# Norms, output product, residual and second norm as one pipeline by token tile; masks in the scan; late cached values in the keys' buffers

**Profiler page.** One profiled execution on the slowest core, in us unless ns is written; L12 is line 12 of the kernel. 1 busy time (PEld: TensorE's weight loads), 2 busy tenths in 40 slices (PEclk: granted clock), 3 DMA queues, 4 the chain that ended last, 5 costly groups with the idle time before them and its releaser, 6 DMA issues. The chain is left out here.

```text
span 2264.2 us, 28784 instructions
## 1 busy us (share of the span) xinstructions
PE 2027.6 (90%) x10595; PEld 1610.4 (71%) x10595; DVE 1391.7 (61%) x2519; ACT 697.1 (31%) x883; POOL 651.7 (29%) x467
## 2 busy tenths in 40 slices
PE   4999675748478999999999999998999999999996
PEld 2985442434177878888888887886888888888884
DVE  3312354822264897877796797744866666666664
ACT  2000201730202335534534543452323232222321
POOL 0000112000002466645645655652322222212220
PEclk8999776869789999999999999999999999999998
DMA  6323634143112458957965975889988888888881
GB/s 241 132 51 4 229 115 150 75 150 104 65 56 71 140 180 297 345 163 253 344 211 184 339 282 162 310 311 346 363 297 289 283 299 281 294 287 284 299 279 56
DMA packets 217295, 488.20 MB, mean 216 GB/s; under 512 B 31272, under 2 KB 99368, under 8 KB 212464
## 3 DMA queue, kind: packets, MB, share of 16 engines
q1 hardware_dynamic: 177600, 319.13, 43.1%
q0 software_dynamic: 36864, 134.23, 16.4%
q10 hardware_dynamic: 2736, 33.60, 3.7%
HBM read 410.07 MB, written 76.57 MB: 215 GB/s over the span
## 5 line engine op out<-in xcount | busy, mean ns | idle before, releaser
L1579 PE MATMUL experts_ps<-h2h,u_high 128*128 128x512 f32 x1024 | 408.6, 399 | 5.8 <-POOL u_low L359 5.6
L359 POOL TENSOR_TENSOR u_low<-u_raw,u_high 128x1024 fp32r<-128x1024 f32 x128 | 321.5, 2512 | 316.8 <-ACT u_high L1649 190.7
L1605 PE MATMUL experts_ps<-s_vh,s_ah 128*128 128x512 f32 x1024 | 399.4, 390 | 8.4 <-DVE s_al L1851 8.4
L1579 PE MATMUL experts_ps<-h2h,u_low 128*128 128x512 f32 x1024 | 400.3, 391 | 0.0
L1579 PE MATMUL experts_ps<-h2l,u_high 128*128 128x512 f32 x1024 | 399.4, 390 | 0.0
L1605 PE MATMUL experts_ps<-s_vh,s_al 128*128 128x512 f32 x1024 | 399.3, 390 | 0.0
L1605 PE MATMUL experts_ps<-s_vl,s_ah 128*128 128x512 f32 x1024 | 399.1, 390 | 0.0
L1466 POOL DMA_INDIRECT gather_rows<-in_v_tab,expert_index x128 | 156.6, 1224 | 524.9 <-DVE u_raw L1860 501.3
L1849 DVE TENSOR_TENSOR s_vl<-s_vr,s_vh 128x1024 fp32r<-128x1024 f32 x128 | 156.8, 1225 | 209.8 <-ACT s_vh L1673 209.8
L1673 ACT CAST s_vh<-s_vr 128x1024 fp32r<-128x1024 f32 x128 | 135.0, 1055 | 463.4 <-PE experts_ps L1605 446.2
L1605 PEld LDWEIGHTS experts_ps<-s_vh,s_ah 128*128 128x128 f32 x1024 | 192.8, 188 | 48.9 <-issue 8.8
(11 more groups left out here) (328 smaller groups left out, 2605.1 us busy)
## 6 DMA issues: line engine op xcount, KB each, us to landing
u_raw<-in_uT SPq DMA_DIRECT2D x128, 512.0 KB
s_vr<-in_v_tab SPq DMA_DIRECT2D x128, 512.0 KB, 5.4
scratch_HG<-s_ar SPq DMA_DIRECT2D x128, 256.0 KB
scratch_G<-token_gates ACTq DMA_DIRECT2D x16, 2048.0 KB
s_ar<-scratch_HG SPq DMA_DIRECT2D x128, 256.0 KB
token_gates<-scratch_G SPq DMA_DIRECT2D x32, 1024.0 KB, 10.4
wa<-in_w_ada SPq DMA_DIRECT2D x12, 2048.0 KB, 9.0
past_k<-in_cache_kT SPq DMA_DIRECT2D x8, 1024.0 KB, 7.6
```

The costliest lines, as they stand in the source:

```text
L359: eng.tensor_tensor(self.low[:, s, :, :], self.raw[:, s, :, :], self.high[:, s, :, :].bitcast(F32), ALU.subtract).then_inc(self.low_done, 1)
L1579: mm = pe.matmul(hP[:, slot, :], w[:, slot, k, :], x[:, k, 0:SEQ], start=(k == 0 and w is u.high and x is m.h2h), stop=(k == KD - 1 and w ...
L1605: mm = pe.matmul(yP[:, y, :], a[:, s, t * P:(t + 1) * P], v[:, s, d], start=(first and s == 0 and a is ah and v is vh), stop=(last and s = ...
```

**Starting point.**

- Median of 3 runs: 2268.72 us (2266.41 to 2268.84)
- Profiled execution, its own time: 2265.91 us
- Its span, first to last instruction: 2264.2 us
- TensorE busy: 2027.6 us, 90% of the span
- VectorE, ScalarE, GpSimd busy: 1391.7, 697.1, 651.7 us
- Granted clock, mean over the span: 0.942 of full

**Reference program.**

```
proj = h @ w_in                                   # q, k, v, z, xbc, dt
z = einsum('bqhd,bkhd->bhqk', q, k) * HEAD_DIM ** -0.5        # stick-breaking attention
log_keep = where(valid, log_sigmoid(-z), 0)
after = cumsum(log_keep, reverse) - log_keep
w = where(valid, exp(log_sigmoid(z) + after), 0);  o = w @ v
attn_o = rmsnorm(o, g_attn_norm)                              # 512 wide
y, h_fin = ssd_scan(...)                                      # 64-token chunks, state kept
ssd_o = rmsnorm((y + d_skip * xs) * silu(zgate), g_ssd_norm)  # 512 wide
mix = concatenate([attn_o, ssd_o]) @ w_out
x = x + gt1 * rmsnorm(mix, g_post_mix)
h2 = rmsnorm(x, g_pre_ffn) * (1 + sc2) + sh2
f = peer_ffn(h2, w_pq, sub_keys, u_tab, v_tab)                # query product, top-k, 16384 experts
x = x + gt2 * rmsnorm(f, g_post_ffn)
rmsnorm(x, g) = x * rsqrt(mean(x * x) + EPS) * g
```

**Change tried.** Three edits. First, the masks of attention become tensors that live through `scan` and `attend`, and GpSimd builds them behind its last copy of `scan`; `attend` no longer builds or waits for them. `recycle` moves from behind `attend` to ahead of it. Second, the values of sequences 3 to 6 are loaded into the four key buffers once the second batch's scores are made, and those of sequence 7 into the first value buffer after the first sampled output; SP no longer waits for the sampled rows at the end of `attend`: ScalarE does, ahead of its squares of the fifth tile. Third, the four steps of `mix` become one block that goes by token tile. TensorE turns two tiles ahead, then multiplies tile t, turns tile t + 2 and turns the normed rows of tile t - 1. The product stays in PSUM until the gate step reads it from there (no copy). Scale and shift of h2 are two VectorE passes over a tile, the high part is rounded by ScalarE and the low part is VectorE's, tile by tile, so `column_products` finds both ready; the sampled rows are turned ahead of it. All loads of the block stand at its start in SP's queue: gains, w_out, gates, x, the first two w_pq blocks.

```diff
+CAP = 40.0
+ATT_AT = {(0, 3): 0, (1, 3): 512, (0, 2): 1024, (0, 0): 1408, (1, 2): 1536, (1, 0): 1920, (0, 1): 2048, (1, 1): 2304}
+ATT_W, ATT_S = 2560, 4 * (PAST + LSEQ)
...
+            pool.memset(m.att_hide[:, :], CAP).then_inc(hide_made, 1)
+            pool.memset(m.att_keep[:, :], 1.0).then_inc(hide_made, 1)
+            pool.memset(m.att_keep_s[:, :], 1.0).then_inc(hide_made, 1)
+            pool.tensor_scalar(m.att_corner[:, :], m.later[:, 0, :], -1.0, -FAR, ALU.add, ALU.mult).then_inc(hide_made, 1)
+            pool.wait_ge(hide_made, 4)
+            for g, t in ATT_AT:
+                e = ATT_AT[g, t] + (t + 1) * P
+                pool.tensor_scalar(m.att_hide[:, e - P:e], m.att_corner[:, :], CAP, None, ALU.add)
+                pool.memset(m.att_keep[:, e - 1:e], 0.0)
+            pool.memset(m.att_keep_s[:, PAST + LSEQ - 1:ATT_S:PAST + LSEQ], 0.0).then_inc(hide_made, 1)
...
+    v_first = [sb("past_v0", [P, NB, 512])[:, :, :], sb("past_v1", [P, NB, 512])[:, :, :],
+               spare[:, 0:2048].rearrange("p (j n) -> p j n", j=NB)]
+    NV = len(v_first)
+    v_at = lambda b: v_first[b] if b < NV else kc[:, b - NV, :, :] if b < NV + NB else v_first[0]
+    k_in, v_in = [sem(f"past_k_in{s}") for s in range(NB)], [sem(f"past_v_in{b}") for b in range(NSEQ)]
...
-            for b in range(NV, NSEQ):
-                sp.wait_ge(o_made, NP + b - NV + 1)
+            sp.wait_ge(z_made, NP + 2)
+            for b in range(NV, NV + NB):
                 load_v(b)
-                if b - NV == NB - 1:
-                    load_new(NP + 1)
+            sp.wait_ge(o_made, NP + 1)
+            load_v(NSEQ - 1)
+            sp.wait_ge(o_made, NP + NB)
+            load_new(NP + 1)
...
-                                 T["past_o"][:, b, :].rearrange("(h q) d -> q h d", h=H)).then_inc(o_back, 16)
-            sp.wait_ge(o_back, 16 * NSEQ)
...
+def mix(nc, m, T, sem, sb, psctx, wide):
...
+    flat = wide.gate[:, :, :].rearrange("p j t -> p (j t)")
+    oT = flat[:, 0:2 * D].rearrange("p (s k t) -> p s k t", s=2, k=KD)
+    x1n = flat[:, 2 * D:4 * D].rearrange("p (s d) -> p s d", s=2)
+    junk = flat[:, 4 * D:6 * D].rearrange("p (s d) -> p s d", s=2)
+    h2 = flat[:, 6 * D:8 * D].rearrange("p (s k t) -> p s k t", s=2, k=KD)
+    w = [t[:, k, :] for t in (wide.v, wide.rows) for k in range(KD // 2)]
+    x1, g = sb("x1", [P, NT, D]), sb("g_mix", [P, KD])
...
+            sp.dma_start(g[:, :], T["g_mix"]).then_inc(g_in, 16)
+            for k in range(KD):
+                sp.dma_start(w[k], T["w_out"][k * P:(k + 1) * P, :]).then_inc(w_in[k], 16)
+            res.load(sp, T)
+            for n in range(2):
+                ring.load(sp, n, n, True)
+            for t in range(NT):
+                sp.wait_ge(added, t + 1)
+                sp.dma_start(T["x1"][t * P:(t + 1) * P, :], x1[:, t, :]).then_inc(stored, 16)
+            sp.wait_ge(stored, 16 * NT)
...
+            def turn(t):
+                pe.wait_ge(o_normed, 2 * t + 2)
+                if t:
+                    pe.wait_ge(taken, t)
+                for k in range(KD):
+                    mm = pe.transpose(tP[:, k, :], m.oN[:, t, k * P:(k + 1) * P], m.ident[:, :])
+                mm.then_inc(turned, 1)
+
+            def products(t):
+                pe.wait_ge(taken, t + 1)
+                if t >= 2:
+                    pe.wait_ge(stepped, t - 1)
+                for k in range(KD):
+                    if t == 0:
+                        pe.wait_ge(w_in[k], 16)
+                    for h in range(2):
+                        mm = pe.matmul(acc[:, t % 2, h * 512:(h + 1) * 512], oT[:, t % 2, k, :], w[k][:, h * 512:(h + 1) * 512],
+                                       start=(k == 0), stop=(k == KD - 1))
+                mm.then_inc(made, 1)
+
+            def turn_h2(t):
+                pe.wait_ge(x_normed, t + 1)
+                if t:
+                    pe.wait_ge(h_scaled, t)
+                for k in range(KD):
+                    mm = pe.transpose(hP[:, k, :], x1n[:, t % 2, k * P:(k + 1) * P], m.ident[:, :])
+                mm.then_inc(h_turned, 1)
+
+            turn(0)
+            turn(1)
+            for t in range(NT):
+                products(t)
+                if t + 2 < NT:
+                    turn(t + 2)
+                if t:
+                    turn_h2(t - 1)
+            turn_h2(NT - 1)
+            pe.wait_ge(h_done, NT)
+            for k in range(KD):
+                mm = pe.transpose(tP[:, k, :], h2[:, (NT - 1) % 2, k, :], m.ident[:, :])
+            mm.then_inc(rows_made, 1)
...
+            for t in range(3):
+                o_square(t)
+            for t in range(NT):
+                act.wait_ge(made, t + 1)
+                square(acc[:, t % 2, :], 0, m.stat[:, t:t + 1], y_sq, t + 1)
+                if t + 3 < NT:
+                    o_square(t + 3)
+                if t:
+                    h2_high(t - 1)
+                act.wait_ge(added, t + 1)
+                square(x1[:, t, :], 1, x_stat[:, t:t + 1], x_sq, t + 1)
+            h2_high(NT - 1)
+            act.wait_ge(rows_made, 1)
...
+            def o_scale(t):
+                dve.wait_ge(o_root, t + 1)
+                for half in range(2):
+                    v = m.oN[:, t, half * 512:(half + 1) * 512]
+                    dve.tensor_scalar(v, v, o_rstd[:, 2 * t + half:2 * t + half + 1], None, ALU.mult).then_inc(o_normed, 1)
+
+            def take_turned(t):
+                dve.wait_ge(turned, t + 1)
+                if t >= 2:
+                    dve.wait_ge(made, t - 1)
+                dve.tensor_tensor(oT[:, t % 2, :, :], tP[:, :, :], spread(g[:, :], 2, P), ALU.mult).then_inc(taken, 1)
+
+            def h2_scale(t):
+                dve.wait_ge(h_turned, t + 1)
+                if t >= 2:
+                    dve.wait_ge(low_done, t - 1)
+                v, p = h2[:, t % 2, :, :], hP[:, :, :]
+                if t < NT - 1:
+                    dve.tensor_tensor(v, p, spread(m.scale[:, 1, :, 0], 2, P), ALU.mult).then_inc(h_scaled, 1)
+                    dve.wait_ge(h_scaled, t + 1)
+                    dve.tensor_tensor(v, v, spread(m.shift[:, 1, :, 0], 2, P), ALU.add).then_inc(h_done, 1)
+                else:
                     for k in range(KD):
+                        by_seq = lambda u: u[:, k, :].rearrange("p (b i) -> p b i", b=NSEQ)
+                        op = dve.tensor_tensor(by_seq(v), by_seq(p), spread(m.scale[:, 1, k, 1:NCOND], 2, LSEQ), ALU.mult)
+                    op.then_inc(h_scaled, 1)
+                    dve.wait_ge(h_scaled, NT)
+                    for k in range(KD):
+                        op = dve.tensor_tensor(by_seq(v), by_seq(v), spread(m.shift[:, 1, k, 1:NCOND], 2, LSEQ), ALU.add)
+                    op.then_inc(h_done, 1)
+
+            def h2_low(t):
+                dve.wait_ge(high_done, t + 1)
+                dve.tensor_tensor(m.h2l[:, :, cols(t)], h2[:, t % 2, :, :], m.h2h[:, :, cols(t)].bitcast(F32), ALU.subtract
+                                  ).then_inc(low_done, 1)
+
+            def add_step(t):
+                dve.wait_ge(y_root, t + 1)
+                if t:
+                    dve.wait_ge(added, t)
+                dve.scalar_tensor_tensor(step, acc[:, t % 2, :], m.rstd[:, t:t + 1], gates[:, t // (NT - 1), :],
+                                         ALU.mult, ALU.mult).then_inc(stepped, 1)
+                dve.wait_ge(stepped, t + 1)
+                dve.wait_ge(res.base_in[t], 16)
+                dve.tensor_tensor(x1[:, t, :], x1[:, t, :], step, ALU.add).then_inc(added, 1)
+
+            def x_scale(t):
+                dve.wait_ge(x_root, t + 1)
+                if t >= 2:
+                    dve.wait_ge(h_turned, t - 1)
+                dve.tensor_scalar(x1n[:, t % 2, :], x1[:, t, :], x_rstd[:, t:t + 1], None, ALU.mult).then_inc(x_normed, 1)
+
+            for t in range(3):
+                o_mean_of(t)
+                o_scale(t)
+                if t == 0:
+                    dve.wait_ge(g_in, 16)
+                if t < 2:
+                    take_turned(t)
+            dve.wait_ge(res.came, 16 * (2 + NSEQ))
+            dve.tensor_tensor(gates[:, :, :], gates[:, :, :], spread(post[:, :], 1, 2), ALU.mult).then_inc(gate_ready, 1)
+            dve.wait_ge(gate_ready, 1)
+            for t in range(NT):
+                if t + 2 < NT:
+                    take_turned(t + 2)
+                mean(y_sq, t + 1, m.stat[:, t:t + 1], D, y_mean)
+                if t:
+                    h2_scale(t - 1)
+                add_step(t)
+                if t + 3 < NT:
+                    o_mean_of(t + 3)
+                mean(x_sq, t + 1, x_stat[:, t:t + 1], D, x_mean)
+                if t:
+                    h2_low(t - 1)
+                if t + 3 < NT:
+                    o_scale(t + 3)
+                x_scale(t)
+            h2_scale(NT - 1)
+            h2_low(NT - 1)
...
+            m.att_hide, m.att_keep = s2("att_hide", [P, ATT_W], BF16), s2("att_keep", [P, ATT_W], BF16)
```

(3 more changed lines are left out.)

280 lines of the change are left out of this document (81 added, 199 removed).

**After the run.** Faster: a run takes 2.6% less time than it did.

The changed kernel takes 2208.07 us (median of 4 runs, 2206.38 to 2208.62), the kernel before beside it 2267.56 us (4 runs): a ratio of 0.974, 95% interval 0.9726 to 0.9753. The forecast was 2213 us in a range from 2202 to 2231. The profiled execution took 2208.48 us, its span 2206.7 us, 57.5 us less than before.

A forecast was written before the change was run, and what follows sets the result against it. It took 71.2 us around the full 69.0 us output product, plus mask and cached-value waits in attention, as chains of waits. Terms summed to -54.9 us from 2265.91; with 2.8 for the median, 2213.8, forecast as 2213 us, range 2202 to 2231.

The forecast's parts named there:

- Masks: Attention's opening: VectorE's first take follows the scores instead of waiting for GpSimd's masks, 7.3 us gained.
- Contention in the scan: Scan: GpSimd's mask fills may hold VectorE instructions by the shared port, 0.5 us lost, bounds 0 and 4.5.
- Late cached values: Attention's end: second batch's outputs run without waiting for cached values, at full clock, 14.3 us gained.
- Between attention and mixer: Stretch between the stages: sampled rows' return hides, semaphore clearing is paid earlier; 1.5 us gained, bounds 0 and 3.0.
- Mixer: Mixer start to query product: pipelining by token tile takes 108.9 us against 140.2, 31.3 us gained.
- Query product: Query product: first block unchanged, eight transposes and one copy go behind the last block, 1 us gained.
- Experts: Expert stage behind the edits: not edited, length taken as unchanged, 0 us.
- From span to median: Whole kernel: the median of runs stands 2.8 us above the profiled execution, added to reach 2213.8 us.
- the first: Attention's end: waits only change their name, to late new values and low clock; costs 7.0 us, 2220; chance 0.12.
- the second: Mixer pipeline: hand-overs between four engines bind it, paid once per tile; 17 us lost, 2230 us; chance 0.11.
- the fourth: Attention's opening or scan: masks still waited for, or scan held by 4.5 us; 2220 us; chance 0.04.
- The third: Mixer loop: TensorE's clock falls as transposes waiting for VectorE cut its products; 138 us instead of 69, 2282; chance 0.03.

The follow-up runs named there:

- the fillers: Changed kernel with four reordering edits, plus TensorE products nobody reads behind the mixer's loop and at the experts' opening: 2197.32 us, ratio 0.9697.
- mixer back: Changed kernel with norms, output product, residual and second norm as four stages over all tokens again, query product splitting its input: 2243.34 us, ratio 0.9891.
- the values put back: Changed kernel with late cached values again loaded into three buffers in turn, each when its output product is done: 2221.09 us, ratio 0.98.

**Why the prediction was right, and where it was not.**

The mechanism of all three edits held. By spans the sum was -54.9 and is -57.5 us, and some luck is in that: the terms of the edits came out 4.6 us better than forecast, and the experts, put at 0, took 2.0 of it back.

- **Masks:** -7.3 forecast, -7.37 measured. **Contention in the scan:** 0.5 taken, its bound of 0 is what happened. The scan's last instruction ends at 371.46 against 371.60. The rule of the shared port (the Trainium skill, SBUF — State Buffer, "SBUF: two separate sides") didn't bite there: beside the fills VectorE's passes have their old lengths (two scalings of the state 0.95 us, a copy of 128x512 0.69, as before). It bit where I hadn't looked. It says that a VectorE instruction with two SBUF inputs and a GpSimd instruction that reads SBUF exclude each other. In the tail GpSimd's power stands beside VectorE's low part, and moving that pass took the power from 1.45 to 0.54 us.
- **Late cached values:** -14.3 forecast, -14.8 measured in attention. Two errors cancel: new values come 1.0 us behind the weights, not ahead (each issue 0.78 us, not 0.55), and the way from the first batch's end to the last weight copy is 3.9 us, not 4.9, since TensorE's clock no longer falls there.
- **Between attention and mixer:** -1.5 forecast; -2.6 there and +1.3 where the clearing now stands, -1.3.
- **Mixer:** -31.3 forecast, -33.7 measured: start 10.2 (10.5), loop 75.4 (77.5), tail 20.9 (20.9). The chain from a product's end to its normed rows, forecast at 11.8 us, is 10.0 for tile 3 (548.22 to 558.26), and TensorE asks for the rows 4.6 us later: the slack was right. The loop is the mis-sized term: a group of eight transposes takes 1.04 us alone but 0.87 among products, so six cost 5.2 us, not 6.5, and the half clock at the start 1.5 instead of 2. The bound that a power of one column is no dearer than the 1.19 us of five was wrong beside the low part. The tail's exact hit is partly luck: the sum lets VectorE's last pass end the block, but ScalarE's copy of the sampled rows does (580.41 + 1.01), 0.7 us later, and the last power took 1.45 us instead of 1.2; the 0.8 us allowed for hand-overs and shorter transposes (1.97 instead of 2.2) paid for both.
- **Query product:** -1 forecast, -2.15 measured. The end gave its 1.1; a gap of 1.0 us behind the first block, which I had not read, went as well. The first block took 9.97 us (10.03): the clock, not the split, sets it.
- **Experts:** 0 forecast, +2.0 measured, all in the opening, so that "nothing behind changes" failed by the prediction's own sign. TensorE waits 6.3 us for the key table there, and the second score product ran at 0.50 in the changed kernel (3.70 us) and at 1.00 in the one before (1.96 us). It is a matter of clock, as the fillers show; whether the change brings it about is open. Of the profiles without fillers at this place, the one before has 12.9 us, two have 13.3 and 13.4 and ten 14.9 to 15.2; among the ten is "mixer back", so the pipeline alone isn't the cause.
- **From span to median:** the 2.8 us that I added for the difference between the profiled execution and the median did not exist after the change (2208.48 and 2208.07). With the sum's 2.6 us and the 0.4 us by which the median now lies below the profiled execution, that makes 5.8; 0.8 of it had been taken off by rounding 2213.8 to 2213, which was 4.9 us too high.

Of the rivals, the first is refuted by the values put back, the second by the loop that didn't move under 2.5 us more of VectorE work per tile, the fourth by the first take. Of the first, 1.0 us of waiting for new values is left, not 7.0. The third needs TensorE to stop in the loop; it is busy in all of it, and the window has 0.98, half clock in the first product only. The Trainium skill (TensorE: Matmul & The Clock Gate, "HAM oscillation — how this bites in real kernels") asks for a wait behind each group of products; none is there, so this case doesn't test the rule.

**What to carry to other kernels.**

Read how busy the bounding engine is in the stage itself: stages that take turns around a full TensorE can run beside it by tile. Of 71.2 us ahead of and behind the products 31.1 stayed here, about one tile's chain at each end, and the loop grew by 6.4. Shorten that chain next, by moving what it doesn't need (a weight split, the remainder of the tile before) into the loop's slack. A gain of 1 us is judged by the stretch where it is made, not by the total, as long as untouched stages move by 2 to 4 us.
